# Two more octets with stored weight sums, one of them a new seven-product octet, in the last matrix product of a decoder block

## The chip, the cores and the metric

The kernel runs on one core of one Trainium2 chip. The metric is device time in microseconds (us) of one execution. Three runs of the kernel before took 1501.88 to 1502.95 us, median 1502.23 us.

## The reference, cut to what matters

The reference is one decoder block on 256 tokens of width 2048 in float32: an attention branch and a gated delta branch, an output projection, and then a feed-forward part. Only the last part is touched:

```python
h = _rmsnorm(x, ln2_w)                                       # 256 x 2048
u = jax.nn.relu(jnp.einsum("bsd,df->bsf", h, w_ff1))         # 256 x 8192
x = x + jnp.einsum("bsf,fd->bsd", jnp.square(u), w_ff2)      # 8192 x 2048 weights
```

## The kernel before

**Stages.** The 8192 hidden features are worked in two halves of 4096. For each half there is a first product (eight groups of 512 features, eight steps each, 64 steps) and a second product (two passes over 1024 output columns each). A pass walks eight octets, an octet being 512 rows of `w_ff2`. The order on the chip is first product of half 0, second product of half 0, first product of half 1, second product of half 1.

**Splitting.** TensorE multiplies float32 as three products of rounded parts: high by high, low by high, high by low. So each weight piece of 128x1024 is copied by ScalarE into `hi` (line 1524 in the second product, 1107 elsewhere) and VectorE then writes `lo` = piece - `hi` (line 2192, 1574 elsewhere). There are four slots of `hi` and `lo`: ScalarE may split piece p when TensorE has used piece p-4, and TensorE waits on `lo_ready` ahead of each piece.

**Plain and seven-product octets.** A plain octet (line 1074) is four pieces and 48 matmuls of 512 columns. A seven-product octet (line 1052) treats tokens, rows and columns as 2x2 blocks and needs seven block products, so seven pieces and 42 matmuls; four of its pieces are `t1` to `t4`, differences of weight blocks. On the token side GpSimd makes four sums (`token_sums`), which ScalarE and VectorE split.

**Where the weight sums come from.** In a LOCAL octet VectorE makes `t1` to `t4` during the pass (line 2223). In a STORED octet they are made earlier, by `stored_sums`: a step brings 1 MB of weights in, does three VectorE subtractions and sends 1 MB of sums to the DRAM tensor `w_sums`. Two steps make an octet of one pass. There are 24 steps: twelve early ones moved by the SP queue, twelve late ones moved by GpSimd's queue (`sum_in`, `sum_out`, lines 581 and 586), of which seven run beside half 0's first product. In both halves octets 0, 3 and 6 are STORED, 2 and 5 LOCAL, 1, 4 and 7 plain.

**Weight tiles.** `raw` has four slots of 1 MB, filled by the SP queue in order (`product_tile`, line 378). A plain or LOCAL octet takes two tiles (2 MB). A STORED octet takes four: tile 0 of 1 MB, tile 1 of 512 KB, and tiles 2 and 3 of 1 MB each from `w_sums`. The issue of a tile waits until the tile four places earlier has been used (`octet_used`): for the four tiles of a STORED octet that is when the low parts of its pieces 2, 3, 6 and 7 (counted from 1) are written. The seven pieces of a STORED octet read these places:

```python
which, k = ((0, 0), (0, 2), (1, 0), (2, 0), (3, 2), (2, 2), (3, 0))[n]
```

So piece 4 is the first that reads tile 2, piece 5 the first that reads tile 3; piece 6 reads tile 2 for the last time, piece 7 tile 3.

Of the kernel before, what the change touches and what calls it, by code (L numbers as in the profile page):

```python
# [32 lines left out]
F32 = mybir.dt.float32  # L33
# [6 lines left out]
P = 128  # L40
# [3 lines left out]
N = 512  # L44
# [27 lines left out]
PIECES = 4  # L72
# [4 lines left out]

OCTETS = 8
PRODUCTS = ("b11", "b21", "b22", "t1", "t2", "t3", "t4")
LOCAL = ((2, 5), (2, 5))  # L80
STORED = ((0, 3, 6), (0, 3, 6))
SEVENS = tuple(tuple(sorted(LOCAL[half] + STORED[half])) for half in range(2))
OCTET_PIECES = [[len(PRODUCTS) if o in sevens else 4 for o in range(OCTETS)] for sevens in SEVENS]
HALF_PIECES = [2 * sum(pieces) for pieces in OCTET_PIECES]
MORE_PIECES = HALF_PIECES[0] - 64

STORED_OCTETS = [(half, np_, o) for half in (1, 0) for np_ in range(2) for o in STORED[half]]
SUM_STEPS = [20, 28, 36, 44, 51, 56, 61, 66, 71, 76, 81, 86, 227, 234, 240, 245, 251, 261, 268, 276, 284, 292, 300, 308]
EARLY_STEPS, MIX_STEPS = 12, 5
LATE_STEPS = len(SUM_STEPS) - EARLY_STEPS  # L90
STORED_SUMS = 3 * len(SUM_STEPS)
HALF_TILES = [2 * sum(4 if o in stored else 2 for o in range(OCTETS)) for stored in STORED]
MORE_QUADS = (HALF_TILES[0] - 32) // 4
SUMS = 8
# [12 lines left out]
def build_block(nc, x, positions, inv_freq, ln1_w, w_in, conv_w, a_log, dt_bias, gdn_norm_w, w_gdn_proj,  # L107
                q_norm_w, k_norm_w, w_swa_proj, w_out, ln2_w, w_ff1, w_ff2, out):
    ctx = ExitStack()
    with ctx:  # L110
        KB = 1024

        def sb(name, shape, dt, at):
            return nc.alloc_sbuf_tensor_at(name, shape, dt, offset=int(at * KB) + BASE)
# [96 lines left out]

        def place_u(half):

            at = (100, 128, 114, 168, 136, 182, 196, 214)

            def one(name, o, part):
                seven = o in SEVENS[half]
                return sb(f"{name}{half}_{o}", [P, 7, 2, P] if seven else [P, 4, TT * P], F32R,
                          at[o] + part * (7 if seven else 4))
            return [one("u_hi", o, 0) for o in range(OCTETS)], [one("u_lo", o, 1) for o in range(OCTETS)]  # L220
        u_hi, u_lo = zip(*(place_u(half) for half in range(2)))

        early = [sb(f"early_sum{n}", [P, 2, 2 * N], F32, 100 + 8 * n) for n in range(2)]
        late = [sb(f"late_sum{n}", [P, 2, 2 * N], F32, (214, 196)[n]) for n in range(2)]
        r_rows = nc.dram_tensor("r_rows", (TT * P,), F32).ap()
        w_sums = nc.dram_tensor("w_sums", (len(STORED_OCTETS), P, 4, 2, N), F32).ap()

# [28 lines left out]
        piece_used = sem("piece_used")  # L256
# [14 lines left out]
        QF0 = QE + 4  # L271
# [24 lines left out]
        def piece0(half):  # L296
            return 8 * (QG1 if half else QG0) + MORE_PIECES * half
# [16 lines left out]

        def sums_before(half, np_, o):
            before = 2 * len(LOCAL[0]) * half + len(LOCAL[half]) * np_ + LOCAL[half].index(o)
            return STORED_SUMS + 4 * before

        def weight_sum(half, np_, o, n):

            return t_sums[half][n][:] if n in t_sums[half] else raw[:, tile_at(half, np_, o, 1) % RAW, 0:2, :]

        def summed(h):
            return (early if h < EARLY_STEPS else late)[h % 2]

        def sums_now(at, after):

            return [h for h, step in enumerate(SUM_STEPS) if step + after == at]

        def source(half, np_, o, n):  # L330

# [16 lines left out]
        def _(sp):  # L348
# [10 lines left out]
            def product_tile(half, i, np_, o, which):  # L359

                t = tile_at(half, np_, o, which)
                if i < RAW:
                    sp.wait_ge(lo_ready, piece0(half) + 2 * i - 6)
                else:
                    octet_used(half, *tiles_of(half)[i - RAW])
                dst, k = raw[:, t % RAW], 32 * half + 4 * o
                if o in STORED[half] and which >= 2:
                    n = STORED_OCTETS.index((half, np_, o))
                    if half == 0:
                        for b in range(2):  # L370
                            sp.wait_ge(ev[f"l_out{b}"], 16 * n + 16 - 8 * EARLY_STEPS)
                    src = w_sums[n, :, 2 * which - 4:2 * which - 2]
                    dst = dst.rearrange("p (q k) n -> p q k n", k=2)
                elif o in STORED[half] and which:
                    dst, src = dst[:, 0:2], w_2_v[:, k + 2:k + 4, span(N * (2 * np_ + 1), N)]
                else:
                    src = w_2_v[:, k:k + 4, span(N * (2 * np_ + which), N)]
                sp.dma_start(dst, src).then_inc(landed[t % RAW], 16)
# [93 lines left out]
        def _(pool):  # L472
# [109 lines left out]
                    .then_inc(ev[f"l_in{h % 2}"], 16)  # L582

            def sum_out(h):
                pool.wait_ge(ev["t_made"], 3 * h + 3)
                pool.dma_start(w_sums[h // 2, :, :, h % 2, :], summed(h)[:].rearrange("p r (c n) -> p (r c) n", c=2))\
                    .then_inc(ev[f"l_out{h % 2}"], 16)

# [8 lines left out]
            for o in range(OCTETS):  # L597
                if o:
                    if o - 1 in SEVENS[0]:
                        token_sums(0, o - 1)  # L600
                if h < len(SUM_STEPS):
                    sum_out(h)
                    if h + 2 < len(SUM_STEPS):
                        sum_in(h + 2)
                    h += 1
            for o in SEVENS[1]:
                token_sums(1, o)


        @block.tensor  # L610
# [491 lines left out]
        def _(act):  # L1102
# [390 lines left out]
                return step  # L1493

            def late_stored(half, b):
                if half == 0:
                    act.wait_ge(ev[f"l_out{b}"], 8 * LATE_STEPS)

            def u_hi_step(half, g):
                def plain():  # L1500
                    if g == OCTETS - 1:
                        late_stored(half, 0)
                    f(u_hi[half][g][:], us[g % 2][:], ACT.Copy, (ev["u_made"], g + 8 * half + 1), ev["u_hi"])

                def parts():
                    u = us[g % 2]
                    if g == OCTETS - 2:
                        late_stored(half, 1)
                    act.wait_ge(ev["u_made"], g + 8 * half + 1)
                    act.activation(u_hi[half][g][:, 0:2], u[:, :, 0:P].rearrange("p (c k) t -> p c k t", c=2), ACT.Copy)  # L1510
                    act.activation(u_hi[half][g][:, 2], u[:, 2:4, P:2 * P], ACT.Copy).then_inc(ev["u_hi"], 1)
                return parts if g in SEVENS[half] else plain
# [57 lines left out]
        def _(dve):  # L1570
# [64 lines left out]
                        first_lo(k)  # L1635
                return step

            def stored_sums(at):

                for h in sums_now(at, 0):  # L1640
                    b = summed(h)
                    lower, upper = b[:, 1], b[:, 0].rearrange("p (c n) -> p c n", c=2)
                    if h < EARLY_STEPS:
                        dve.wait_ge(ev[f"t_in{h % 2}"], 16 * (h // 2) + 16)
                    else:
                        dve.wait_ge(ev[f"l_in{h % 2}"], 16 * ((h - EARLY_STEPS) // 2) + 16)
                    dve.tensor_tensor(upper, b[:, :, N:2 * N], upper, ALU.subtract).then_inc(ev["t_made"], 1)
                    dve.wait_ge(ev["t_made"], 3 * h + 1)
                    dve.tensor_tensor(lower[:, N:2 * N], lower[:, N:2 * N], b[:, 0, 0:N], ALU.subtract)\
                        .then_inc(ev["t_made"], 1)  # L1650
                for h in sums_now(at, 1):
                    lower = summed(h)[:, 1]
                    dve.wait_ge(ev["t_made"], 3 * h + 2)
                    dve.tensor_tensor(lower[:, 0:N], lower[:, 0:N], lower[:, N:2 * N], ALU.subtract)\
                        .then_inc(ev["t_made"], 1)

# [671 lines left out]
            for half, (qf, qnext) in enumerate(((QF0, QF1), (QF1, None))):  # L2328
                for g in range(8):
                    steps = {}  # L2330
                    if half == 0 and g == 0:
                        steps = {1: x_lo(3)}
                    elif g:
                        steps = {0: f_read(half, g - 1), 3: u_lo_step(half, g - 1)}
                        if g - 1 in SEVENS[half]:
                            steps[6] = s_lo_step(half, g - 1)
                    ahead(qf + g, 8, steps, more=MORE_PIECES * half,
                          then=(lambda p, half=half: piece(half, p)) if g == 7 else None,
                          more_steps=(lambda p, half=half: between(half, p - 8)) if g == 7 else
                          None if half else lambda p, g=g: stored_sums(8 * (QF0 + g) + p))  # L2340
                for p in range(HALF_PIECES[half] + 1):
                    between(half, p)
                    if p + PIECES < HALF_PIECES[half]:
                        piece(half, p + PIECES)
                    elif half == 0 and p < HALF_PIECES[half]:
                        split(qnext, p + PIECES - HALF_PIECES[half], MORE_PIECES)
# [27 lines left out]
```

## Time and profile before

| | us |
|---|---|
| median of three runs | 1502.23 |
| the profiled execution's own time | 1503.15 |
| its span, first to last instruction | 1501.3 |
| first product of half 0, from 815.6 | 178.5 |
| second product of half 0, from 994.1 | 162.4 |
| first product of half 1, from 1156.5 | 178.5 |
| second product of half 1, from 1335.0 | 162.7 |

Times inside the profile are us from the start of the span. A matmul's printed length includes its pipeline, so the pace of TensorE is the distance between starts. Idle times stand in brackets at the end of a row, with what ended them.

### The profile page before, as it was taken

Reading aid. Unit: us, or ns where it says so; the run is one execution under the profiler, and the core shown is the slowest. Engines: PE = TensorE matmul, PEld = TensorE weight load, DVE = VectorE, ACT = ScalarE, POOL = GpSimd, SP = SyncE. Lnnn points to the kernel's source line nnn. Section 1 sums busy time; section 2 is a strip of 40 time slices with the busy share of each in tenths; the row PEclk is TensorE's granted clock in tenths of the full one; section 3 lists DMA queues with packets and bytes.
Section 4 is the critical chain, followed back from the end, with each engine's and each line's share of the span. In section 5 each row is a group of like instructions: output and inputs, shape, how many; then the busy total and the mean of one; then the engine's idle time right before and its main releaser. Section 6 shows DMA issues by size and latency. Waiting matters only on the chain.

```text
span 1501.3 us, 19534 instructions
## 1 busy us (share of the span) xinstructions
PE 1494.2 (100%) x7450; PEld 1257.9 (84%) x7450; DVE 1143.3 (76%) x1362; ACT 811.1 (54%) x925; POOL 130.9 (9%) x169
## 2 busy tenths in 40 slices
PE   9999999999999999999999999999999999999999
PEld 7888888888888888888888888888888888888877
DVE  6877756878787877876666777778988566578978
ACT  6555444676664544544444544456655445466654
POOL 6000000000041100100000111110000111110000
PEclk9999999999999999999999999999999999999999
DMA  8878897745545444446799888766877656666874
GB/s 293 216 256 294 302 341 264 241 159 169 171 166 168 141 140 162 144 142 205 268 320 326 268 287 293 244 224 221 302 261 265 193 188 195 191 222 217 311 283 149
DMA packets 156889, 345.37 MB, mean 230 GB/s; under 512 B 8336, under 2 KB 8848, under 8 KB 153488
## 3 DMA queue, kind: packets, MB, share of 16 engines
q1 hardware_dynamic: 148960, 317.09, 62.9%
q0 software_dynamic: 6592, 25.17, 4.7%
q10 hardware_dynamic: 1264, 2.13, 0.4%
q8 instruction: 46, 0.75, 0.2%
q14 instruction: 27, 0.22, 0.0%
HBM read 317.11 MB, written 27.26 MB: 229 GB/s over the span
## 4 chain that ended last, share of the span: by engine, by line
PE 93%; DVE 3%; DMA 2%; ACT 0%; issue 0%; SPq 0%; ACTq 0%; DVEq 0%
PE banks L630 46%; PE banks L1006 16%; PE banks L1052 9%; PE banks L1009 8%; PE banks L1074 6%; DVE lo L2192 2%; DMA raw<-in_w_ff 2%; PE banks L646 1%; DVE t_sums L2223 1%; PE banks L903 1%; PE banks L912 1%; DMA raw<-w_sums 0%; PE banks L788 0%; PE banks L764 0%; PE banks L667 0%
## 5 line engine op out<-in xcount | busy, mean ns | idle before, releaser
L1574 DVE TENSOR_TENSOR lo<-raw,hi 128x1024 fp32r<-128x1024 f32 x383 | 472.0, 1237 | 251.1 <-ACT hi L1107 249.9
L1107 ACT ACTIVATE hi<-raw 128x1024 fp32r<-128x1024 f32 x383 | 404.5, 1059 | 444.0 <-PE banks L630 263.5
L630 PE MATMUL banks<-hi,st 128*128 128x512 f32 x1584 | 499.1, 396 | 0.0
L630 PEld LDWEIGHTS banks<-hi,st 128*128 128x128 f32 x1584 | 290.6, 189 | 55.8 <-DVE lo L1574 0.7
L1006 PE MATMUL banks<-st,hi 128*128 128x512 f32 x1024 | 321.6, 395 | 0.0
L630 PE MATMUL banks<-lo,st 128*128 128x512 f32 x792 | 309.4, 391 | 0.0
L1009 PEld LDWEIGHTS banks<-st,lo 128*128 128x128 f32 x1024 | 192.4, 188 | 45.4
L1524 ACT ACTIVATE hi<-raw 128x1024 fp32r<-128x1024 f32 x160 | 168.7, 1061 | 110.6 <-PE banks L1074 61.8
L2192 DVE TENSOR_TENSOR lo<-raw,hi 128x1024 fp32r<-128x1024 f32 x160 | 192.5, 1222 | 22.0 <-ACT hi L1524 16.9
L1009 PE MATMUL banks<-st,lo 128*128 128x256 f32 x1024 | 201.1, 278 | 0.0
L630 PEld LDWEIGHTS banks<-lo,st 128*128 128x128 f32 x792 | 149.2, 188 | 31.6
L1006 PEld LDWEIGHTS banks<-st,hi 128*128 128x128 f32 x1024 | 156.0, 189 | 0.2
L1052 PE MATMUL banks<-hi,u_hi 128*128 128x512 f32 x280 | 109.9, 392 | 1.7 <-DVE lo L2192 1.6
L1052 PE MATMUL banks<-hi,u_lo 128*128 128x512 f32 x280 | 109.0, 389 | 0.0
L1052 PE MATMUL banks<-lo,u_hi 128*128 128x512 f32 x280 | 109.0, 389 | 0.0
L1074 PE MATMUL banks<-hi,u_hi 128*128 128x512 f32 x192 | 74.7, 389 | 0.0
L1074 PE MATMUL banks<-hi,u_lo 128*128 128x512 f32 x192 | 74.7, 389 | 0.0
L1074 PE MATMUL banks<-lo,u_hi 128*128 128x512 f32 x192 | 74.7, 389 | 0.0
L1052 PEld LDWEIGHTS banks<-hi,u_hi 128*128 128x128 f32 x280 | 52.6, 188 | 15.7 <-DVE lo L2192 4.9
L1052 PEld LDWEIGHTS banks<-lo,u_hi 128*128 128x128 f32 x280 | 52.6, 188 | 11.0
L1052 PEld LDWEIGHTS banks<-hi,u_lo 128*128 128x128 f32 x280 | 52.6, 188 | 10.5
L630 PE MATMUL banks<-hi,mix_hi 128*128 128x512 f32 x128 | 50.3, 393 | 0.0
(311 smaller groups left out, 1650.4 us busy)
## 6 DMA issues: line engine op xcount, KB each, us to landing
raw<-in_w_ff SPq DMA_DIRECT2D x116, 1024.0 KB, 5.9
raw<-in_w_in SPq DMA_DIRECT2D x99, 1024.0 KB, 5.0
raw<-w_sums SPq DMA_DIRECT2D x24, 1024.0 KB, 5.1
raw<-in_w_out SPq DMA_DIRECT2D x16, 1024.0 KB, 7.7
early_sum<-in_w_ff SPq DMA_DIRECT2D x12, 1024.0 KB, 8.0
w_sums<-early_sum SPq DMA_DIRECT2D x12, 1024.0 KB, 9.5
late_sum<-in_w_ff POOLq DMA_DIRECT2D x12, 1024.0 KB, 7.2
w_sums<-late_sum POOLq DMA_DIRECT2D x12, 1024.0 KB, 5.8
```

The source lines that it names most:

```text
L630: last = pe.matmul(acc[:, t], x_t, v[:, (i + more) % PIECES, kk, :], start=m == 0 and kk == 0 and a == 0, stop=m == n - 1 and kk == 1 and ...
L646: last = pe.transpose(dst[:, b, P * t:P * t + P], src(t, b), ident[:])
L903: last = pe.matmul(blk(W[0], h), Ls[:, l % 2, h, :], diag[:, 1, h, :], start=True, stop=True)
L912: last = pe.matmul(blk(W[3], h), diag[:, 0, h, :], Pc[:, h, :], start=True, stop=True)
L1006: pe.matmul(dst[:, b], hi[:, slot, kk, P * b:P * b + P], st[:, k].rearrange("p s t -> p (s t)"), start=k == 0, stop=False)
L1009: last = pe.matmul(dst[:, b, 0:TT * P], lo[:, slot, kk, P * b:P * b + P], st_hi[:, k], start=False, stop=k == KC - 1)
L1052: last = pe.matmul(banks[name], w[:, kk, :], v[:, slot, kk, :], start=o == 0 and kk == 0 and a == 0, stop=alone and o == SEVENS[half][-1] ...
L1074: last = pe.matmul(banks[t], w[:, 2 * m + kk, P * t:P * t + P], v[:, slot, kk, :], start=begins and m == 0 and kk == 0 and a == 0, stop=o ...
L1107: act.activation(hi[:, (i + more) % PIECES], raw[:, i // 2 % RAW, 2 * (i % 2):2 * (i % 2) + 2, :], ACT.Copy)\
L1524: act.activation(hi[:, (piece0(half) + p) % PIECES], src, ACT.Copy).then_inc(hi_ready, 1)
L1574: dve.tensor_tensor(lo[:, (i + more) % PIECES], raw[:, i // 2 % RAW, 2 * (i % 2):2 * (i % 2) + 2, :], hi[:, (i + more) % PIECES].bitcast(F ...
L2192: dve.tensor_tensor(lo[:, a % PIECES], src, hi[:, a % PIECES].bitcast(F32), ALU.subtract)\
```

## The change

In half 1 octet 4 goes from plain to STORED and octet 5 from LOCAL to STORED; only octet 2 stays LOCAL. Octets 3, 4, 5 and 6 of both passes are then STORED, one behind the other. Half 1 has ten stored octet-passes where it had six; the first six take the twelve early steps, and the last four (octets 3 to 6 of the second pass) are made in eight new steps beside the first product of half 1, through two 8 KB buffers, by GpSimd's queue. The token parts of octets 1, 4 and 7 of half 1 move to other addresses.

```diff
-LOCAL = ((2, 5), (2, 5))
-STORED = ((0, 3, 6), (0, 3, 6))
+LOCAL = ((2, 5), (2,))
+STORED = ((0, 3, 6), (0, 3, 4, 5, 6))
...
-STORED_OCTETS = [(half, np_, o) for half in (1, 0) for np_ in range(2) for o in STORED[half]]
+STORED_OCTETS = [[(half, np_, o) for np_ in range(2) for o in STORED[half]] for half in range(2)]
+STORED_OCTETS = STORED_OCTETS[1][:6] + STORED_OCTETS[0] + STORED_OCTETS[1][6:]
...
+LAST_STEPS = [6, 12, 17, 25, 28, 36, 44, 52]
...
-            at = (100, 128, 114, 168, 136, 182, 196, 214)
+            at = (100, 214, 114, 168, 128, 182, 196, 80) if half else (100, 128, 114, 168, 136, 182, 196, 214)
...
+        last = [sb(f"last_sum{n}", [P, 2, 2 * N], F32, (182, 196)[n]) for n in range(2)]
...
+        def made_before(h):
+            return 3 * h + (FIRST_LOCAL if h >= FIRST_STEPS else 0)
...
+        def last_now(at, after):
+            return [FIRST_STEPS + n for n, step in enumerate(LAST_STEPS) if step + after == at]
...
-                    if half == 0:
+                    if 2 * n >= EARLY_STEPS:
                         for b in range(2):
                             sp.wait_ge(ev[f"l_out{b}"], 16 * n + 16 - 8 * EARLY_STEPS)
...
-            for o in SEVENS[1]:
-                token_sums(1, o)
+
+            pool.wait_ge(piece_used, piece0(0) + HALF_PIECES[0] + PIECES)
+            sum_in(FIRST_STEPS)
+            sum_in(FIRST_STEPS + 1)
+            h = FIRST_STEPS
+            for g in range(OCTETS):
+                if g and g - 1 in SEVENS[1]:
+                    token_sums(1, g - 1)
+                while h < ALL_STEPS and LAST_STEPS[h - FIRST_STEPS] < 8 * g + 8:
+                    sum_out(h)
+                    if h + 2 < ALL_STEPS:
+                        sum_in(h + 2)
+                    h += 1
...
             def late_stored(half, b):
-                if half == 0:
-                    act.wait_ge(ev[f"l_out{b}"], 8 * LATE_STEPS)
+                act.wait_ge(ev[f"l_out{b}"], 8 * ((ALL_STEPS if half else FIRST_STEPS) - EARLY_STEPS))
...
+                    if half and g == OCTETS - 3:
+                        late_stored(half, 0)
...
-                          None if half else lambda p, g=g: stored_sums(8 * (QF0 + g) + p))
+                          (lambda p, g=g: stored_sums(8 * g + p, last_now)) if half else
+                          lambda p, g=g: stored_sums(8 * (QF0 + g) + p))
```

## Rows read from the trace of the kernel before

**Rows 1.** The page: span, busy time by engine (us, share, instructions).

```profile
span 1501.3 us, 19534 instructions
PE 1494.2 (100%) x7450; PEld 1257.9 (84%) x7450; DVE 1143.3 (76%) x1362; ACT 811.1 (54%) x925; POOL 130.9 (9%) x169
```

**Rows 2.** Windows: the four feed-forward stages, each engine's busy time, clock, DMA share, GB/s.

```profile
815.60:994.10 178.50, 178.50 (x1030) 155.86 (x1029) 130.00 (x130) 91.50 (x106) 32.39 (x33) 1.00 0.80 266
994.10:1156.50 162.40, 161.64 (x711) 132.63 (x710) 144.25 (x134) 101.02 (x98) 0.00 (x0) 1.00 0.76 266
1156.50:1335.00 178.50, 178.50 (x1027) 155.74 (x1026) 113.38 (x108) 86.20 (x97) 23.89 (x20) 1.00 0.60 188
1335.00:1497.70 162.70, 161.70 (x710) 132.34 (x708) 143.38 (x134) 98.16 (x95) 0.00 (x0) 1.00 0.70 251
```

**Rows 3.** The chain that ended last, half 1's second product: start, length, what.

```profile
1335.12 9.53 PE banks L1052 x42
1344.65 10.88 PE banks L1074 x48
1355.53 12.25 PE banks L1052 x54
...
1371.63 8.80 DMA raw<-in_w_ff
1380.52 1.23 DVE t_sums L2223
...
1456.87 10.88 PE banks L1074 x48
```

**Rows 4.** TensorE in time at the waits of octet 5 (pass 1) and octet 2 (pass 2).

```profile
1389.14 0.39 PE L1052 MATMUL banks<-lo,u_hi 128*128 128x512 f32 x1
1389.75 0.50 PE L1052 MATMUL banks<-hi,u_hi 128*128 128x512 f32 x1 [0.21 <-DVE lo L2192]
1390.08 0.40 PE L1052 MATMUL banks<-hi,u_lo 128*128 128x512 f32 x1
...
1440.62 0.40 PE L1052 MATMUL banks<-lo,u_hi 128*128 128x512 f32 x1
1441.63 0.51 PE L1052 MATMUL banks<-hi,u_hi 128*128 128x512 f32 x1 [0.61 <-DVE lo L2192]
```

**Rows 5.** The chain at a late tile of sums, half 0's second product.

```profile
1131.85 7.28 DMA raw<-w_sums
1139.15 1.07 ACT hi L1524
1140.24 1.24 DVE lo L2192
1141.53 4.38 PE banks L1052 x18
```

**Rows 6.** VectorE in time: low parts back to back in octets 2 and 3, pass 1.

```profile
1357.88 4.63 DVE L2192 TENSOR_TENSOR lo<-t_sums,hi 128x1024 fp32r<-128x1024 f32 x4
1369.24 5.03 DVE L2192 TENSOR_TENSOR lo<-raw,hi 128x1024 fp32r<-128x1024 f32 x4 [0.41 <-ACT hi L1524]
```

**Rows 7.** SP's issues of the tiles that follow octet 3's tiles 2 and 3.

```profile
1370.49 0.37 SPq L378 DMA_DIRECT2D raw<-in_w_ff  x1
...
L378 SPq DMA_DIRECT2D raw<-in_w_ff x1: 367/367/367, 1371.6 to 1371.6; - x1
...
1374.30 0.37 SPq L378 DMA_DIRECT2D raw<-in_w_ff  x1
...
1452.51 0.37 SPq L378 DMA_DIRECT2D raw<-in_w_ff  x1
```

**Rows 8.** Pairs of `w_sums` tiles, then a lone one: issue times, us to landing.

```profile
L378 SPq DMA_DIRECT2D raw<-w_sums x2: 338/358/377, 1388.6 to 1389.1; - x2
DMA to landing us min/median/max: 4.9/6.0/7.0
...
L378 SPq DMA_DIRECT2D raw<-w_sums x2: 339/358/378, 1440.5 to 1441.0; - x2
DMA to landing us min/median/max: 4.9/5.9/6.9
...
L378 SPq DMA_DIRECT2D raw<-w_sums x2: 338/338/339, 1470.3 to 1471.0; - x2
DMA to landing us min/median/max: 5.1/6.1/7.1
...
L378 SPq DMA_DIRECT2D raw<-w_sums x1: 338/338/338, 1409.6 to 1409.6; - x1
DMA to landing us min/median/max: 7.4/7.4/7.4
```

**Rows 9.** VectorE in time: one step of stored sums beside half 0's first product.

```profile
941.03 1.22 DVE L1647 TENSOR_TENSOR late_sum<-late_sum 128x1024 f32<-128x1024 f32 x1
942.29 0.69 DVE L1649 TENSOR_TENSOR late_sum<-late_sum 128x512 f32<-128x512 f32 x1
...
944.03 0.69 DVE L1654 TENSOR_TENSOR late_sum<-late_sum 128x512 f32<-128x512 f32 x1
```

**Rows 10.** The page: GpSimd's transfers of the late steps, us to landing last.

```profile
late_sum<-in_w_ff POOLq DMA_DIRECT2D x12, 1024.0 KB, 7.2
w_sums<-late_sum POOLq DMA_DIRECT2D x12, 1024.0 KB, 5.8
```

**Rows 11.** GpSimd in time: the token sums of octets 5 and 6 in half 1 begin.

```profile
1295.49 1.65 POOL L568 TENSOR_TENSOR u_sums<-us_odd 128x256 f32<-128x256 f32 x1 [39.72 <-DVE us_odd L2178]
...
1317.78 1.65 POOL L568 TENSOR_TENSOR u_sums<-us_even 128x256 f32<-128x256 f32 x1 [17.44 <-DVE us_even L2178]
```

More of the change, by code:

```diff
@@ L85 @@
 MORE_PIECES = HALF_PIECES[0] - 64
-STORED_OCTETS = [(half, np_, o) for half in (1, 0) for np_ in range(2) for o in STORED[half]]
+STORED_OCTETS = [[(half, np_, o) for np_ in range(2) for o in STORED[half]] for half in range(2)]
+STORED_OCTETS = STORED_OCTETS[1][:6] + STORED_OCTETS[0] + STORED_OCTETS[1][6:]
 SUM_STEPS = [20, 28, 36, 44, 51, 56, 61, 66, 71, 76, 81, 86, 227, 234, 240, 245, 251, 261, 268, 276, 284, 292, 300, 308]
+LAST_STEPS = [6, 12, 17, 25, 28, 36, 44, 52]
 EARLY_STEPS, MIX_STEPS = 12, 5
-LATE_STEPS = len(SUM_STEPS) - EARLY_STEPS
-STORED_SUMS = 3 * len(SUM_STEPS)
+FIRST_STEPS, ALL_STEPS = len(SUM_STEPS), len(SUM_STEPS) + len(LAST_STEPS)
+FIRST_LOCAL = 4 * 2 * len(LOCAL[0])
 HALF_TILES = [2 * sum(4 if o in stored else 2 for o in range(OCTETS)) for stored in STORED]
@@ L316, in sums_before @@
             before = 2 * len(LOCAL[0]) * half + len(LOCAL[half]) * np_ + LOCAL[half].index(o)
-            return STORED_SUMS + 4 * before
+            return 3 * (ALL_STEPS if half else FIRST_STEPS) + 4 * before
         def weight_sum(half, np_, o, n):
@@ L323, in summed @@
         def summed(h):
-            return (early if h < EARLY_STEPS else late)[h % 2]
+            return (early if h < EARLY_STEPS else late if h < FIRST_STEPS else last)[h % 2]
+        def made_before(h):
+            return 3 * h + (FIRST_LOCAL if h >= FIRST_STEPS else 0)
         def sums_now(at, after):
             return [h for h, step in enumerate(SUM_STEPS) if step + after == at]
+        def last_now(at, after):
+            return [FIRST_STEPS + n for n, step in enumerate(LAST_STEPS) if step + after == at]
         def source(half, np_, o, n):
@@ L584, in sum_out @@
             def sum_out(h):
-                pool.wait_ge(ev["t_made"], 3 * h + 3)
+                pool.wait_ge(ev["t_made"], made_before(h) + 3)
                 pool.dma_start(w_sums[h // 2, :, :, h % 2, :], summed(h)[:].rearrange("p r (c n) -> p (r c) n", c=2))\
@@ L600, in _ @@
                         token_sums(0, o - 1)
-                if h < len(SUM_STEPS):
+                if h < FIRST_STEPS:
                     sum_out(h)
-                    if h + 2 < len(SUM_STEPS):
+                    if h + 2 < FIRST_STEPS:
                         sum_in(h + 2)
                     h += 1
-            for o in SEVENS[1]:
-                token_sums(1, o)
+            pool.wait_ge(piece_used, piece0(0) + HALF_PIECES[0] + PIECES)
[10 more added lines that the diff above has]
+                    h += 1
         @block.tensor
@@ L1495, in late_stored @@
             def late_stored(half, b):
-                if half == 0:
-                    act.wait_ge(ev[f"l_out{b}"], 8 * LATE_STEPS)
+                act.wait_ge(ev[f"l_out{b}"], 8 * ((ALL_STEPS if half else FIRST_STEPS) - EARLY_STEPS))
             def u_hi_step(half, g):
                 def plain():
-                    if g == OCTETS - 1:
+                    if half == 0 and g == OCTETS - 1:
                         late_stored(half, 0)
@@ L1636, in right_lo, with stored_sums @@
                 return step
-            def stored_sums(at):
-                for h in sums_now(at, 0):
+            def stored_sums(at, now=sums_now):
+                for h in now(at, 0):
                     b = summed(h)
@@ L1647, in stored_sums @@
                     dve.tensor_tensor(upper, b[:, :, N:2 * N], upper, ALU.subtract).then_inc(ev["t_made"], 1)
-                    dve.wait_ge(ev["t_made"], 3 * h + 1)
+                    dve.wait_ge(ev["t_made"], made_before(h) + 1)
                     dve.tensor_tensor(lower[:, N:2 * N], lower[:, N:2 * N], b[:, 0, 0:N], ALU.subtract)\
                         .then_inc(ev["t_made"], 1)
-                for h in sums_now(at, 1):
+                for h in now(at, 1):
                     lower = summed(h)[:, 1]
-                    dve.wait_ge(ev["t_made"], 3 * h + 2)
+                    dve.wait_ge(ev["t_made"], made_before(h) + 2)
                     dve.tensor_tensor(lower[:, 0:N], lower[:, 0:N], lower[:, N:2 * N], ALU.subtract)\
```

## The prediction, on record ahead of the result

> **What bounds the kernel now.** I read the page first, for the engine that is busy all the time. It is TensorE: 1494.2 of 1501.3 us [rows 1]. The profiled execution took 1503.15 us, 1.85 more than its span and 0.92 above the median of the runs, 1502.23. I make the sum as a difference and add it to either. Then the windows by stage: TensorE fills both first products without a gap (178.50 of 178.50) and loses about a microsecond by the busy count in half 1's second product, where VectorE is busy 143 of 163 us [rows 2]. So TensorE sets the time, and the change is worth what it takes from TensorE less the new waits it brings.
>
> Third, the chain in half 1's second product gives the pace [rows 3]. A seven-product octet is 42 matmuls in 9.53 us, a plain one 48 in 10.88: 0.2267 us a matmul, 1.36 us a piece of six. The chain also leaves TensorE, for a transfer and then the sums of LOCAL octet 5. Fourth, TensorE's own starts there show what that costs: 1389.14 to 1389.75 and on to 1390.08 where 0.2267 each is the pace, so 0.38 + 0.11 = 0.49 us [rows 4]. In the second pass the wait is in octet 2 (1440.62 to 1441.63), and octet 5 has none. Octet 2 stays LOCAL, so that one I leave in both kernels.
>
> **What the change removes.** Octet 4 goes from 48 to 42 matmuls in each of two passes: 12 x 0.2267 = 2.72 us. Octet 5 has no sums in the pass any more, so its wait of 0.49 us goes. Together -3.21 us, which is hardly over the 0.2% (3.0 us) that a measurement of this kernel can tell from no change.
>
> **What it adds to the engines.** Six pieces more over both passes (octet 4) are six more copies and six more low parts, and eight sums of octet 5 leave VectorE. Low parts back to back follow each other by (4.63 - 1.22) / 3 = 1.14 us [rows 6], seven of them 8.0 us in an octet of 9.52. ScalarE's copy is 1.07 [rows 5], 7.5 us an octet. Neither engine becomes the bound by its own work. I cost them at nothing.
>
> **What it adds to the first product of half 1.** Eight steps of 1.22 + 0.69 + 0.69 = 2.6 us on VectorE [rows 9], 20.8 us, and octet 4's token parts, split like those of the other seven-product octets. Half 0's first product carries seven such steps, VectorE is busy 130.00 us there against 113.38 in half 1, and TensorE has no gap in either [rows 2]. I cost this at nothing; the cover is VectorE's 65 us of idle time, and without it the price would be up to 20.8 us. On GpSimd's queue each `sum_out` waits for VectorE and each `sum_in` behind it for the landing of that `sum_out`, and the token sums queue behind them. A step of the stage is 178.5 / 64 = 2.79 us. The first step of sums is at 6 x 2.79 = 16.7 us after the two `sum_in` are issued, which land in 7.2 us [rows 10]. The last subtractions of steps 44 and 52 come one step later, at 1156.5 + 45 x 2.79 = 1282 and 1304; with about 2 us in the step, the transfer of 5.8 us and its issue they are out by 1291 and 1313. ScalarE waits for these two ahead of the high parts of octets 5 and 6, which cannot begin before 1295 and 1318 [rows 11]. Four to five us are left in both places, so nothing waits. SP's new wait on `l_out` is met before the second product begins.
>
> **What it adds to the weight queue: the term that decides.** A STORED octet wants 3.5 MB in 9.52 us. Before, every STORED octet stood between octets of 2 MB. Now four stand in a row: tiles 2 and 3 of octet 4 are issued when pieces 6 and 7 of octet 3 are split, those of octet 5 when pieces 6 and 7 of octet 4 are, and so on. I follow this loop from rows.
>
> Call X the time at which SP issues tile 2. It does so when the low part of piece 6 of the octet before is written; in pass 1 X is 1370.49, and the next issue follows at 1371.6 [rows 7]. The nearest rows for two tiles of sums issued one close behind the other are three pairs [rows 8]: the second lands 0.5 + 7.0 = 7.5, 0.5 + 6.9 = 7.4 and 0.7 + 7.1 = 7.8 us after the first was issued. Here the second is issued 1.14 us after the first, not 0.5, but the first needs 4.9 us alone, and the second comes 2.5 behind it, later than 1.14 + 4.9 = 6.04. I take X + 7.5. From landing to TensorE's start is 1141.53 - 1139.13 = 2.40 us (copy, low part, semaphores) [rows 5]. So piece 5, the first that reads tile 3, can start at X + 9.9.
>
> Pass 1, octet 4: X + 9.9 = 1380.39. Octet 2 starts at 1355.53 [rows 3], two octets and four pieces later TensorE is there: 1355.53 + 2 x 9.52 + 4 x 1.36 = 1380.01. It waits 0.38 us. For the next turn of the loop, piece 6's low part ends one low part after that of piece 5: landing + 1.11 (copy [rows 5]) + 1.14 + 1.22 = X + 10.97, and SP issues 0.03 later. So the loop takes 11.0 us, against TensorE's 9.52: octet 5 loses 1.48, octet 6 again 1.48. Tile 0 of octet 5 (issue 1374.30, as in the row) comes behind tile 3 in the queue and is there ahead of its need, so it sets nothing. With 0.1 us for the start after a wait [rows 4], pass 1 loses 0.38 + 2 x 1.48 + 0.1 = 3.44 us. Octet 7 is plain and ends the loop.
>
> Pass 2: X = 1452.51 [rows 7], so piece 5 at 1462.41; TensorE is there at 1456.87 + 5.44 = 1462.31 [rows 3]. It loses 0.10 + 2.96 + 0.1 = 3.16. Together +6.6 us.
>
> Bounds of this term. Below: if the second tile needs only its own 4.9 from its own issue, it lands at X + 6.04, the loop takes 9.5 and there is no wait at all: 0. Above: with the slowest pair, 7.8, the loop is 11.3, and the passes lose 4.3 and 4.1, 8.4 us. A lone tile of sums took 7.4 instead of 4.9 once [rows 8] and one 7.28 [rows 5]; each such case at octets 4 to 6 adds 2.5. I take 6.6, since three pairs out of three say 7.4 or more.
>
> The rows put a lone megabyte at 4.9 us and one behind it at 7.4 to 7.8 [rows 8]. The Trainium skill (DMA: Bandwidth & Descriptors, section Anatomy of one DMA) fits a transfer issued by GpSimd as about 2.0 us plus the bytes over 436 GB/s, which would be an estimate of 4.4 for the first and 6.8 for the second. By that the sum would be -0.8 us, as in the second rival.
>
> **Sum.** -2.72 - 0.49 + 6.6 = +3.4 us: 1506.5 for a profiled execution, 1505.6 for the median, 0.22% slower. Half 1's second product would go from 162.7 to about 166 us. With pairs at 7.3 to 7.8 the term is 5.4 to 8.4, so the forecast's own range is 1504.4 to 1507.4.
>
> **The rivals.**
>
> *The tiles are there in time.* The two transfers overlap more than the pairs of rows 8 did, because the second is issued later; it lands at X + 6.04, and the loop keeps up with TensorE. Then the change gives all of -3.21 us: 1499.0. It decides from a second landing of about X + 6.1 downward. Against it: in the three pairs the second landed 2.5 to 2.7 us behind the first (7.4 - 4.9, 7.5 - 4.9, 7.8 - 5.1), though it had been issued only 0.5 to 0.7 later.
>
> *Half hidden.* The second tile lands at X + 6.8, midway between 6.04 and 7.5. The loop takes 10.3, 0.78 more than TensorE; octet 4 has 0.3 and 0.6 us to spare, and the passes lose 0.45 + 0.78 + 0.1 = 1.3 and 0.18 + 0.78 + 0.1 = 1.1. Sum -0.8 us: 1501.4, no change that can be told. Against it: the three pairs, by 0.6 to 1.0 us a turn; for it: the later issue of the second tile. The Trainium skill's fit in DMA: Bandwidth & Descriptors (Anatomy of one DMA) would have it so.
>
> *Late landings.* Two of the twelve deciding tiles land 2.5 us late like the lone one of rows 8. That adds 5: 1510.6. One such gives 1508.1. For it: it happened to some of the lone tiles of both halves; against it: to none of the pairs.
>
> *The eight steps are not hidden.* If the transfers of steps 44 and 52 come 5 us later than in rows 10, ScalarE waits and the splits of the first product with it. A few us more than the forecast.
>
> **How the numbers follow.** The forecast, the loop of tiles 2 and 3, has 0.60; its centre lies just over the line of 3.0 us, so 0.38 of it counts as slower and 0.22 as the same. The tiles in time 0.09 (0.07 faster, 0.02 same, as -3.21 is hardly over the line). Half hidden 0.15, the same. Late landings 0.13, slower. Steps not hidden 0.03, slower. That gives faster 0.07, same 0.39, slower 0.54. The predicted time is the forecast's, 1505.6. The range 1500.5 to 1509.5 takes in the half hidden case and one late landing; it leaves out the tiles in time (0.09) and the case of two or more late landings (about 0.08).
>
> **What the profile after would show.** Right: octet 4's two passes at 42 matmuls; no gap of TensorE in half 1's first product; in octets 4 to 6 a wait of TensorE on `lo` at piece 5, small in octet 4 and about 1.5 us in octets 5 and 6; ScalarE idle ahead of that piece's copy until a `w_sums` transfer ends; issues of tile 2 about 11.0 us apart; tile 3 landing 7.4 to 7.8 after tile 2's issue. Wrong: issues 9.5 us apart and no such waits, which would make it faster, or a gap in the first product, which would put the loss elsewhere. The part I trust least is how long two tiles of sums take when they are issued 1.14 us apart behind other tiles.

## The result, and the profile after

The changed kernel takes 1515.26 us in the median of six runs (1512.16 to 1516.60), the kernel before 1502.27 in the same comparison: ratio 1.0084, 95% interval 1.0071 to 1.0097. It is 13 us slower; forecast were 3.4 us, with a range up to 1509.5. The profiled execution has a span of 1514.0 us, 12.7 more than before.

First the page: busy time, and the second product's lines (now 1072 for seven-product octets, 1094 for plain ones, 2213 for `lo`).

```profile
span 1514.0 us, 19582 instructions
PE 1497.3 (99%) x7438; PEld 1257.3 (83%) x7438; DVE 1164.4 (77%) x1386; ACT 817.2 (54%) x933; POOL 147.6 (10%) x189
L1072 PE MATMUL banks<-hi,u_hi 128*128 128x512 f32 x308 | 123.1, 400 | 11.5 <-DVE lo L2213 11.4
```

Twelve matmuls are gone, as the change says, and TensorE now stands idle 11.5 us ahead of the matmuls of seven-product octets. The windows (columns as in [rows 2]) say where: half 1's first product, its second product, and two short stretches inside the second.

```profile
1156.70:1335.00 178.30, 178.30 (x1025) 155.53 (x1024) 135.95 (x133) 87.02 (x99) 39.86 (x40) 1.00 0.83 283
1335.00:1511.00 176.00, 164.18 (x693) 130.63 (x691) 140.93 (x132) 102.24 (x101) 0.00 (x0) 0.98 0.74 265
1403.00:1410.00 7.00, 5.14 (x16) 3.71 (x16) 5.36 (x5) 5.38 (x6) 0.00 (x0) 0.76 0.92 315
1493.00:1500.00 7.00, 6.50 (x21) 5.18 (x22) 6.88 (x8) 5.04 (x7) 0.00 (x0) 0.76 0.29 106
```

Against [rows 2] VectorE has 22.6 us more work beside the first product, and TensorE still no gap there: the eight steps are hidden. All of the loss is in the second product, 176.0 us against 162.7. The waits of TensorE there (total in us, how many, the longest), first in the kernel before, then in the changed one:

```profile
PE banks L1052 <- DVE lo L2192: 0.8, 2, 0.6
PE banks L1072 <- DVE lo L2213: 11.2, 10, 1.9
```

The chain shows the loop that the prediction described, and its true length (start, length, what; octets 4 to 6 of pass 1, then of pass 2):

```profile
1370.67 8.42 DMA raw<-w_sums
...
1379.12 1.07 ACT hi L1545
...
1380.21 3.51 DVE lo L2213 x3
...
1383.73 7.04 DMA raw<-w_sums
...
1391.89 3.51 DVE lo L2213 x3
...
1395.41 7.51 DMA raw<-w_sums
...
1459.58 7.67 DMA raw<-w_sums
...
1471.89 7.30 DMA raw<-w_sums
...
1483.83 7.28 DMA raw<-w_sums
```

Each transfer here is a tile 3. It lands, ScalarE copies piece 5, VectorE writes three low parts (pieces 5, 6, 7), and with the last one SP issues the next tile 3. A turn is 13.1 and 11.7 us in pass 1, 12.3 and 11.9 in pass 2, where TensorE's octet is 9.52 and the forecast's loop was 11.0.

Last, TensorE in time behind the wait at octet 6, pass 1:

```profile
1403.06 0.40 PE L1072 MATMUL banks<-lo,u_hi 128*128 128x512 f32 x1
1405.31 0.63 PE L1072 MATMUL banks<-hi,u_hi 128*128 128x512 f32 x1 [1.86 <-DVE lo L2213]
1405.74 0.63 PE L1072 MATMUL banks<-hi,u_lo 128*128 128x512 f32 x1
1406.17 0.63 PE L1072 MATMUL banks<-lo,u_hi 128*128 128x512 f32 x1
...
1408.73 0.50 PE L1072 MATMUL banks<-lo,u_hi 128*128 128x512 f32 x1
1409.07 0.39 PE L1072 MATMUL banks<-hi,u_hi 128*128 128x512 f32 x1
```

After a wait of 2.0 us the starts are 0.43 apart for eight matmuls, not 0.2267: the lower of the two clock levels (1.2 GHz for 2.4), as the granted clock of 0.76 in the windows above says for the whole 7 us. It happens a second time from 1494.3. The two stretches cost 1.6 us each.

Adding up the distances between starts of TensorE over 0.2267 us gives 18.0 us in the second product, where before it was 2.0. 18.0 - 2.0 - 2.7 (matmuls) = 13.3; half 0's second product lost 1.0 less than before this time, for a reason that no run shows; that leaves 12.3 of the 12.7. Below, "loses by starts" is this sum.

### The profile page after: what moved, and what is told of

It is laid out like the page before. It is cut to its first block, busy times and chain, and to the rows that moved or that the text cites. A ratio compares the mean times of both kernels' runs of the same rounds, so it can differ in the third digit from the quotient of the medians.

```text
span 1514.0 us, 19582 instructions
## 1 busy us (share of the span) xinstructions
PE 1497.3 (99%) x7438; PEld 1257.3 (83%) x7438; DVE 1164.4 (77%) x1386; ACT 817.2 (54%) x933; POOL 147.6 (10%) x189
## 4 chain that ended last, share of the span: by engine, by line
PE 91%; DMA 4%; DVE 4%; ACT 1%; issue 0%; POOL 0%; ACTq 0%; DVEq 0%; POOLq 0%
PE banks L650 46%; PE banks L1026 16%; PE banks L1072 8%; PE banks L1029 8%; PE banks L1094 6%; DMA raw<-w_sums 3%; DVE lo L2213 2%; PE banks L666 1%; DMA raw<-in_w_ff 1%; PE banks L923 1%; ACT hi L1545 1%; PE banks L932 1%; DVE t_sums L2244 1%; PE banks L808 0%; PE banks L784 0%; PE banks L673 0%
## 5 line engine op out<-in xcount | busy, mean ns | idle before, releaser
L1595 DVE TENSOR_TENSOR lo<-raw,hi 128x1024 fp32r<-128x1024 f32 x383 | 472.4, 1238 | 228.2 <-ACT hi L1127 226.6
L1127 ACT ACTIVATE hi<-raw 128x1024 fp32r<-128x1024 f32 x383 | 404.6, 1059 | 442.8 <-PE banks L650 263.7
L1545 ACT ACTIVATE hi<-raw 128x1024 fp32r<-128x1024 f32 x174 | 182.2, 1059 | 120.8 <-PE banks L1094 49.9
L2213 DVE TENSOR_TENSOR lo<-raw,hi 128x1024 fp32r<-128x1024 f32 x174 | 207.9, 1222 | 42.4 <-ACT hi L1545 38.1
L1072 PE MATMUL banks<-hi,u_hi 128*128 128x512 f32 x308 | 123.1, 400 | 11.5 <-DVE lo L2213 11.4
L1072 PEld LDWEIGHTS banks<-hi,u_hi 128*128 128x128 f32 x308 | 58.5, 190 | 30.1 <-DVE lo L2213 18.1
L1072 PEld LDWEIGHTS banks<-lo,u_hi 128*128 128x128 f32 x308 | 58.7, 190 | 12.6
L1072 PEld LDWEIGHTS banks<-hi,u_lo 128*128 128x128 f32 x308 | 58.6, 190 | 11.6
```

Source lines behind the costliest of these rows:

```text
L1072: last = pe.matmul(banks[name], w[:, kk, :], v[:, slot, kk, :], start=o == 0 and kk == 0 and a == 0, stop=alone and o == SEVENS[half][-1] ...
L1127: act.activation(hi[:, (i + more) % PIECES], raw[:, i // 2 % RAW, 2 * (i % 2):2 * (i % 2) + 2, :], ACT.Copy)\
L1545: act.activation(hi[:, (piece0(half) + p) % PIECES], src, ACT.Copy).then_inc(hi_ready, 1)
L1595: dve.tensor_tensor(lo[:, (i + more) % PIECES], raw[:, i // 2 % RAW, 2 * (i % 2):2 * (i % 2) + 2, :], hi[:, (i + more) % PIECES].bitcast(F ...
L2213: dve.tensor_tensor(lo[:, a % PIECES], src, hi[:, a % PIECES].bitcast(F32), ALU.subtract)\
```

## The experiments

All edits are to the changed kernel. "Before" took 1502.6 to 1503.0 us in the medians beside these runs.

**Pieces in the order of their tiles** (x1_order).

```diff
...
+BY_TILE = ("b11", "b21", "b22", "t1", "t3", "t2", "t4")
...
-                for m, name in enumerate(PRODUCTS):
+                for m, name in enumerate(BY_TILE if half and o in STORED[half] else PRODUCTS):
...
-                    sp.wait_ge(lo_ready, a + (2, 3, 6, 7)[which])
+                    sp.wait_ge(lo_ready, a + (2, 3, 5 if half else 6, 7)[which])
...
```

> In half 1's STORED octets the pieces are taken in the order b11, b21, b22, t1, t3, t2, t4, so each tile of sums is read by two pieces that stand together: tile 2 is used up one piece earlier and tile 3 is wanted one piece later. Bytes and operations are the same. Theory (the loop of tile 3: issue, 7.0 to 7.5 us to landing, a copy of 1.1, the low parts of pieces 5, 6 and 7, next issue, 11.7 to 12.1 us against 9.52 of TensorE): two low parts instead of three, so about 10.8 us a turn, roughly half of the 13 us of waits gone and no stretch at half clock: about 1505 us. Rival (the bytes: four octets of 3.5 MB are more than the queue can move in their time): no difference, 1515.

It took 1502.46 us, ratio 1.0001 (0.9991 to 1.0010): the 13 us are gone, with every byte, matmul and step of sums still there, and the moved token parts and new waits of the change too. The rival of bytes falls. Tiles 2 and 3 of octets 4 and 5 of pass 1, now issued 2.7 us apart (first and last issue, then us from each one's own issue to landing):

```profile
L389 SPq DMA_DIRECT2D raw<-w_sums x2: 339/339/339, 1367.8 to 1370.5; - x2
DMA to landing us min/median/max: 5.3/5.4/5.5
...
L389 SPq DMA_DIRECT2D raw<-w_sums x2: 338/338/339, 1377.3 to 1380.0; - x2
DMA to landing us min/median/max: 7.5/7.6/7.7
```

The gain is larger than expected, and three things come together in it. Tile 3's loop has one low part less, as meant. Tile 3 of octets 4 to 6 landed in 5.3 to 7.5 us, 6.5 in the mean, where it took 7.5 in the mean in the changed kernel, with 2.5 to 3.4 us between the two issues in place of 1.1 to 1.4. And it is wanted one piece (1.36 us) later, which takes up part of a slow turn: its issues are still 9.5 to 11.0 us apart. How much each gives was not separated.

TensorE loses 4.2 us by starts in the second product, none of it at half clock, against 18.0 in the changed kernel and 2.0 before. So most of the 2.7 us of matmuls saved goes in waits, and the time is that of before.

**Another octet LOCAL** (x2_local4): `LOCAL[1] = (4,)`, `STORED[1] = (0, 2, 3, 5, 6)`.

> Octet 4 instead of octet 2 is the LOCAL one of half 1, octets 0, 2, 3, 5 and 6 are STORED: the same bytes, matmuls and steps, but two pairs of STORED octets in place of a row of four. Theory (a STORED octet loses time where another stands right ahead of it, 2 to 2.5 us each): two turns a pass in place of three, about 1508 to 1510 us if the LOCAL octet costs no more at its new place. Rival (the bytes of the pass): 1515.

It took 1514.26 us, ratio 1.0077 (1.0060 to 1.0094), as the rival had it, but not for the rival's reason. The chain of pass 1:

```profile
1365.20 8.48 DMA raw<-in_w_ff
...
1374.25 1.23 DVE t_sums L2244
1375.47 1.14 DVE lo L2213
1376.61 1.13 DVE t_sums L2244
...
1395.78 8.59 DMA raw<-w_sums
```

The turns are still there (octet 6 behind octet 5 waits for a tile 3 of 8.59 us), and LOCAL octet 4, close behind two STORED ones, gets its tiles late, makes its sums late and holds TensorE at VectorE's pace of a sum and a low part in turn. The "if" of the expectation did not hold, so as a count of turns the run is inconclusive.

**Octet 5 alone** (x3_only5): `STORED[1] = (0, 3, 5, 6)`, `LAST_STEPS = [6, 12, 17, 25]`.

> Octet 5 alone goes from LOCAL to STORED, octet 4 stays plain; four steps of sums beside half 1's first product in place of eight. No matmul is saved. Theory (loss per turn of the loop): one turn a pass, octet 6 behind octet 5, 2 x 2.4 us, less the 0.5 us of octet 5's sums: about 1506.5 us. Rival (the queue is only short of rate over a long row): within 1 us of before, 1502.

It took 1506.99 us, ratio 1.0024 (1.0013 to 1.0036), the time that the theory gave, but by another sum. TensorE waits 2.06 us at octet 6 of pass 1 and 1.16 in pass 2, 3.2 where the theory had 4.8, and half clock behind the first adds 1.4, which the theory did not have. The waits are where it put them; that the time fits so well is in part luck.

**Octet 4 alone** (x4_only4): `LOCAL[1] = (2, 5)`, `STORED[1] = (0, 3, 4, 6)`, the same four steps.

> Octet 4 alone goes from plain to STORED, octet 5 stays LOCAL; four steps of sums in place of eight. 2.7 us of matmuls are saved. Theory (loss per turn): octet 4 behind octet 3 loses 2 x 2.4 us, and the sums of LOCAL octet 5 want both its tiles four pieces ahead, while these are issued only when octet 4's first tiles are used, so 1 to 4 us more a pass there: 1506 to 1512 us. Rival (only the bytes): 1 to 2 us above 1502.

It took 1512.57 us, ratio 1.0068 (1.0051 to 1.0084), the theory's upper end. TensorE loses 12.7 us by starts; 3.2 of it in octet 4, and 8.1 in LOCAL octet 5, whose tile takes 8.83 us and whose sums begin at once when it lands:

```profile
1376.76 8.83 DMA raw<-in_w_ff
1385.68 1.23 DVE t_sums L2244
1386.91 1.13 DVE lo L2213
```

So the 13 us are not the sum of two separate edits, though 4.4 and 10.0 us come near it: most of the 10.0 is octet 5's sums inside the pass, which the full change does not have. With the pieces in their old order it did not pay to make octet 5 STORED as well: the full change takes 1515.26.

**Tile 3 on another queue** (e5_pool3).

```diff
...
+            for i, (np_, o, which) in enumerate(tiles_of(1)):
+                if which == 3:
+                    shared[0](1, i, np_, o, which, sp=pool)
...
```

> The changed kernel, with tile 3 of half 1's STORED octets issued by GpSimd's queue in place of SP's (same waits, a semaphore of its own, GpSimd has nothing else to do then). Tile 3 took 7.0 to 7.5 us from its own issue behind tile 2 in SP's queue. If that is the turn in the queue behind tile 2, tile 3 lands in 5 to 6 us on a queue of its own, the loop is about 10 us and the time about 1506. If the two share what moves them whatever their queues, tile 3 lands in 7 to 8 us again and the time stays near 1515, tile 2 rather a little later.

1517.69 us, ratio 1.0095 (1.0078 to 1.0112): no better. The same loop, its transfers now issued by GpSimd (the profiled execution is the slowest of the four, 1523.89 us):

```profile
1372.07 8.02 DMA raw<-w_sums
...
1385.11 7.76 DMA raw<-w_sums
...
1397.79 8.72 DMA raw<-w_sums
```

With pass 2, tile 3 of octets 4 to 6 took 7.5 to 8.7 us; one that GpSimd issued 5.2 us behind its tile 2 (at 1419.5) took 5.3. So it is not the turn in SP's queue that tile 3 waits for; a queue of its own does not help it.

**Half of tile 3** (e6_half3): `dst, src = dst[:, 0:1], src[:, 0:1]` for tile 3 of half 1.

> The changed kernel with only the first half of tile 3 loaded (512 KB in place of 1 MB) in half 1: piece t2 then reads what the slot held before, so that part of the product is left out. If tile 3's time is bytes behind bytes, it lands about 1.3 us earlier, 5.7 to 6.2 us from its issue, the loop is about 10.6 us and the time 1506 to 1508. If it is a fixed delay of a second transfer, it stays near 7 and the time near 1514.

One run: 1507.45 us, the time expected of bytes. Tile 3 of octet 5 in pass 1, issued 1.1 us behind tile 2, lands in 5.4 us, where it took 7.0:

```profile
L389 SPq DMA_DIRECT2D raw<-w_sums x2: 338/338/338, 1381.4 to 1382.6; - x2
DMA to landing us min/median/max: 5.3/5.4/5.4
```

This is the quickest of six. Over octets 4 to 6 of both passes the half tiles took 5.4 to 7.1 us, 6.4 in the mean, against 7.0 to 8.4 and 7.5 of the whole ones: 1.2 us less, where 1.3 were expected. So the bytes count, and a fixed delay alone does not explain tile 3; more than that one run does not show. Behind octet 4 the chain of pass 1 goes through tile 2 and no longer through tile 3, whose issues are 10.7 and 10.1 us apart.

**Order and queue together** (e8_order_pool3).

> Both edits: the pieces in the order of their tiles, and tile 3 on GpSimd's queue. If the queue's order is what is left of the waits in octets 4 to 6, about 1 us under the order alone: 1501. If not, the same as the order alone, 1502.5.

1506.89 us, ratio 1.0025 (1.0015 to 1.0034), some 4 us worse than the order alone. GpSimd's queue is no gain here either.

**Weights in place of sums** (e10_weights): tiles 2 and 3 read from `w_2_v`.

> The changed kernel with tiles 2 and 3 of half 1's STORED octets read from the weights in place of the stored sums: 1 MB each in rows of 2 KB, not 8 KB (the sums are left out of the product). Two weight tiles issued 1.1 to 1.3 us apart landed 8.1 to 8.3 us after the first issue in the kernel before. If the source makes no difference, the loop stays at 11.7 to 12.3 us and the time at 1512 to 1516. If the sums' own layout is the slow part, tile 3 lands near 6.3 us from its issue and the time falls to about 1508.

One run: 1513.85 us. The chain's tile 3 is issued at 1372.66, 1384.27 and 1395.85 and lands in 6.97, 6.94 and 7.87 us. The layout of the sums is not the cause. (The pairs of weight tiles in the kernel before that the expectation names landed up to 9.0 us after the first issue, not 8.3; they are shown below.)

**Tiles 2 and 3 together** (y1_together), the test of the term that the prediction mis-sized.

```diff
-                    sp.wait_ge(lo_ready, a + (2, 3, 6, 7)[which])
+                    sp.wait_ge(lo_ready, a + (2, 3, 7 if half and o in (3, 4, 5) else 6, 7)[which])
```

> The changed kernel with tile 2 of octets 4, 5 and 6 of half 1 held back by one piece, so that tiles 2 and 3 are issued together, 0.5 us apart as in the pairs of the kernel before, in place of 1.2 apart. If the second tile's landing counts from its own issue (7.0 us or a little more whatever the lead of the first), nothing changes on the loop of tile 3: 11.7 us and 1512 to 1516. If it counts from the first tile's issue (7.5 us behind it, as the prediction took it), tile 3 lands about 1 us later than it did, the loop grows by as much, and the time by 4 to 6 us: 1519 or more.

1515.98 us, ratio 1.0079 (1.0062 to 1.0096), as expected if the landing counts from the tile's own issue. With tile 2 only 0.4 to 0.8 us ahead, tile 3 takes the same time from its own issue (pass 1 shown; 7.2 to 7.6 in pass 2):

```profile
1373.06 7.07 DMA raw<-w_sums
1385.15 7.21 DMA raw<-w_sums
1397.38 8.29 DMA raw<-w_sums
```

That the whole time is the same is in part chance. Piece 4 now waits for the later tile 2, so the waits of octets 4 to 6 are 16.4 us by starts against 13.9 in the changed kernel; but no stretch went at half clock, which cost that one 3.2 us.

**For a better kernel.** v1_order is x1_order in more rounds; v2_all_stored makes octet 2 STORED too, with `LAST_STEPS = [6, 10, 14, 18, 21, 25, 28, 32, 36, 40, 44, 48]`; v3_order_only5 is x3_only5 with the new order.

> The changed kernel with the pieces in the order of their tiles (as x1_order), timed in more rounds. Its trace showed 3.1 us of waits in half 1's second product against 2.0 before and 2.7 us of matmuls less. Theory: about 1.5 us under before, 1501.0. Rival (what is gained is lost in the spread of transfers): equal to before.

1503.46 us, ratio 1.0004 (0.9995 to 1.0012): equal to before. This trace loses 5.0 us by starts in the second product, 3.0 more than before, so the waits take all of the 2.7 us.

> As v1_order, and octet 2 of half 1 STORED as well: no octet of half 1 is LOCAL, twelve steps of sums beside the first product, five STORED octets in a row. Theory (with the pieces in the order of their tiles the loop of a tile keeps up with TensorE, whatever the length of the row): octet 2's wait of 1.2 us goes, 1500. Rival (the bytes: 3.5 MB in 9.52 us is more than the queue keeps up over five octets): 2 us or more over v1_order, 1503 to 1508.

1514.02 us, ratio 1.0078 (1.0062 to 1.0094), and the rival is wrong about the place. TensorE's waits from 800 us on, the first line being half 1's first product, the second the second products; then what VectorE waited for in half 1's first product:

```profile
PE banks L1028 <- DVE lo L1597: 6.5, 2, 4.6
PE banks L1074 <- DVE lo L2215: 2.7, 5, 0.8
...
DVE last_sum L1670 <- DMA last_sum<-in_w_ff: 15.4, 4, 7.7
```

Five STORED octets in a row all but keep up with TensorE when the pieces stand in the order of their tiles: octets 2 to 6 of both passes lose 2.4 us by starts. What failed is the cover of the sums: with twelve steps so close together, VectorE stands up to 7.7 us until the weights of a step have landed, TensorE waits behind it in the first product (4.6 us at once), and the mean clock granted there is 0.97.

> As x3_only5 (octet 5 STORED, octet 4 plain, four steps of sums), with the pieces in the order of their tiles. Theory (loop of tile 3): x3's two long waits at octet 6 (2.1 and 1.2 us) and the half clock behind one (1.4 us) go, about 1502. Rival (the place of the octets, not the order, made x3's waits): 1507.

1502.40 us, ratio 0.9995 (0.9986 to 1.0004): x3's 4.4 us are gone with the order alone, and nothing is gained over before. No version tried beats the kernel before by more than its interval.

## Why the prediction was wrong

**What held.** TensorE bound the time; 12 matmuls went; the first product of half 1 hid the eight steps; the loss came from tiles 2 and 3 of STORED octets in a row, in both passes and most of it at piece 5; and the forecast went the right way. Piece 4, for which the prediction had no wait, lost 2.8 us of it.

**The step that failed** is in the term of the weight queue: "the second tile lands at X + 7.5". I took it from pairs issued 0.5 us apart [rows 8] and counted from the first issue. In each of those rows the second tile took 6.9 to 7.1 us from its own issue, and that is what carries over: 7.0 to 8.4 in the changed kernel with issues 1.1 to 1.4 apart, 7.1 to 8.3 with both together (y1_together). Counted from X, tile 3 lands at 8.2 to 9.8. The trace of before had pairs at the right distance, of weight tiles, and I had left them out for being weights, which e10_weights shows makes no difference. Five such pairs in half 1's second product, 1.1 to 1.3 us apart, landed 8.1 to 9.0 us after the first issue, and the second of each took 6.9 to 7.8 from its own; the quickest and the slowest:

```profile
L378 SPq DMA_DIRECT2D raw<-in_w_ff x2: 367/367/367, 1340.4 to 1341.7; - x2
DMA to landing us min/median/max: 5.3/6.1/6.9
...
L378 SPq DMA_DIRECT2D raw<-in_w_ff x2: 383/384/384, 1395.4 to 1396.6; - x2
DMA to landing us min/median/max: 5.3/6.6/7.8
```

With it goes the length of the loop. The prediction went round it from tile 2's issue (X + 7.5, copy, two low parts, 11.0 us). Gone round from tile 3's issue it is about 7.3 to landing, 1.1 for the copy and 3.5 for three low parts, so 11.9. That is 2.4 a turn, not 1.48. With 7.0 from the tile's own issue, and nothing else changed, the prediction's own sum would have come to 10.4 us of waits.

The waits of octets 4 to 6, starts after them included, come to about 14 us against 6.6 forecast. Octet 4 was furthest off: 0.38 and 0.10 us forecast, 2.6 and 1.9 measured. Its tiles 2 and 3 were issued while tiles 0 and 1 of the same octet were still moving, so that tile 2 took 7.0 and 6.1 us, not the 4.9 that the prediction gave it, and tile 3 8.4 and 7.7; the turns that began there were 13.1 and 12.3 us. The pairs of rows 8 had been issued with nothing else moving. The "lone" tiles of 7.4 and 7.28 us, on the other hand, were not alone: the tile ahead of each was still moving for 1.6 us.

**The term that was missing** is the clock. The forecast had waits of 1.5 us and left TensorE's pace behind them at 0.2267. Three waits were about 2.0, and behind two of them eight matmuls each went at half clock: 3.2 us.

**The rivals.** "Tiles in time", "half hidden" and "steps not hidden" fall. The estimate from the Trainium skill's fit (DMA: Bandwidth & Descriptors, Anatomy of one DMA), 6.8 us for the second tile from X, was further from the measured 8.2 to 9.8 than the rows. "Late landings" had the right direction, but it is not a chance of two tiles in twelve: every turn was late.

## What to carry to other kernels

When a ring of buffers feeds an engine in a cycle, close the loop on each buffer by itself: issue, landing, the work until its last reader, next issue. The longest of these is the pace, and a buffer's last reader counts as much as its first: here an order of pieces that puts both readers of a tile together was worth 13 us with no other edit. Take a transfer's time from rows with the same neighbours at the same distance, and count it from its own issue.

## What the runs showed of the hardware

- In the kernel before, a 1 MB tile issued with no other moving landed in 4.9 to 5.4 us. One issued 0.4 to 1.4 us behind a single other one took 6.8 to 8.6 from its own issue in these runs, on the same queue and with source rows of 2 KB or 8 KB alike, and 7.5 to 8.7 on GpSimd's queue (e5_pool3, 1.4 to 1.9 us behind). Issued 2.5 to 3.4 us behind, with the queue kept full, it took 5.3 to 7.5 (x1_order); with half the bytes, 1.1 to 1.4 us behind, 5.4 to 7.1. Why the second tile's time hangs so little on the lead of the first was not settled.
- In the feed-forward part of these traces half clock appeared only behind waits of about 2.0 us and more, for 1.4 to 2.9 us of loss each time, but not behind each such wait: behind 2.02 and 2.06 us it came, behind another of 2.05 (1479.3) it did not, nor behind 2.71 in x2_local4 or 2.85 in e5_pool3. Part of the spread of the six runs (1512 to 1517 us) may be this, but they do not show it: with a mean granted clock of 1.000 the time was 1512.16 and 1514.68, at 0.999 it was 1514.76 and 1516.60, at 0.998 it was 1515.77 and 1515.79.
